# Expert weights: another half chunk loaded ahead, more 4 MB pairs, and the residual added elsewhere

**Trace summary.** One profiled execution on the slowest core, in us unless ns is written; L12 is line 12 of the kernel. 1 busy time (PEld: TensorE's weight loads), 2 busy tenths in 40 slices (PEclk: granted clock), 3 DMA queues, 4 the chain that ended last, 5 costly groups with the idle time before them and its releaser, 6 DMA issues.

```text
span 1085.9 us, 19193 instructions
## 1 busy us (share of the span) xinstructions
PE 1021.0 (94%) x8222; PEld 679.0 (63%) x8222; DVE 334.0 (31%) x938; ACT 118.7 (11%) x281; POOL 6.2 (1%) x15
## 2 busy tenths in 40 slices
PE   6999999999999999998989898986999998999997
PEld 3868546666666666666656565644666665656664
DVE  1487734213132222131313131310313131313233
ACT  2114522000000000001000000000000000000002
POOL 0000001000000000000000000000000000000000
PEclk9999999999999999999999999997999999999999
DMA  9999969999999999999999999999999999999994
GB/s 374 397 422 389 425 267 416 421 418 401 428 436 425 430 436 432 429 433 432 430 433 432 435 427 432 435 427 430 431 431 427 436 430 431 433 422 427 425 426 187
DMA packets 30063, 450.59 MB, mean 415 GB/s; under 512 B 4489, under 2 KB 7229, under 8 KB 9277
## 3 DMA queue, kind: packets, MB, share of 16 engines
q1 hardware_dynamic: 28900, 447.56, 97.2%
q10 hardware_dynamic: 1112, 2.31, 0.6%
HBM read 448.39 MB, written 1.47 MB: 414 GB/s over the span
## 4 chain that ended last, share of the span: by engine, by line
PE 63%; DMA 33%; issue 2%; DVE 1%; SPq 0%; ACT 0%; DVEq 0%
DMA ring<-w_experts 31%; PE bank L1343 28%; PE bank L1426 14%; PE bank L1054 4%; PE bank L1298 4%; PE bank L1289 3%; PE bank L1175 2%; DMA ring<-w_head 2%; PE bank L1310 1%; PE bank L1104 1%; PE bank L1339 1%; PE bank L1399 0%; PE bank L1118 0%; PE bank L1129 0%; PE bank L1144 0%
## 5 line engine op out<-in xcount | busy, mean ns | idle before, releaser
L1343 PE MATMUL bank<-ring,late 128*64 128x256 f32 x4064 | 475.1, 382 | 29.7 <-DMA ring<-w_experts 15.9
L1343 PEld LDWEIGHTS bank<-ring,late 128*64 128x64 f32 x4064 | 285.4, 137 | 174.7 <-issue 29.4
L1426 PE MATMUL bank<-ring,late 128*64 128x256 f32 x2048 | 238.0, 383 | 16.7 <-DMA ring<-w_experts 16.7
L1426 PEld LDWEIGHTS bank<-ring,late 128*64 128x64 f32 x2048 | 142.5, 137 | 100.1 <-issue 27.1
L893 DVE TENSOR_TENSOR late<-bank,gates 64x256 f32<-64x256 f32 x128 | 54.0, 422 | 170.7 <-PE bank L1426 169.9
L913 DVE TENSOR_SCALAR late<-bank 128x256 f32<-128x256 f32 x64 | 27.2, 424 | 225.7 <-PE bank L1343 225.7
L906 DVE TENSOR_SCALAR late<-bank 128x512 f32<-128x512 f32 x32 | 22.1, 691 | 212.8 <-PE bank L1343 212.8
L583 ACT ACTIVATE late<-late 128x512 f32<-128x512 f32 x32 | 20.2, 630 | 501.8 <-DVE late L906 501.8
L1289 PEld LDWEIGHTS bank<-late,x_rows 128*128 128x128 f32 x544 | 62.0, 192 | 7.0 <-issue 6.2
L1289 PE MATMUL bank<-late,x_rows 128*128 128x128 f32 x544 | 65.3, 278 | 0.0
L1298 PE MATMUL bank<-late 128*128 128x256 f32 x256 | 61.1, 393 | 0.0
(11 more groups left out here) (181 smaller groups left out, 438.0 us busy)
## 6 DMA issues: line engine op xcount, KB each, us to landing
ring<-w_experts SPq DMA_DIRECT2D x72, 4096.0 KB, 29.1
ring<-w_experts SPq DMA_DIRECT2D x41, 2048.0 KB, 24.8
ring<-w_head SPq DMA_DIRECT2D x36, 1024.0 KB, 17.9
ring<-w_experts SPq DMA_DIRECT2D x12, 1024.0 KB, 8.7
late<-bias_lines SPq DMA_DIRECT2D x2, 1024.0 KB, 22.0
ahead<-w_experts SPq DMA_DIRECT2D x1, 2048.0 KB, 24.5
x_rows<-x SPq DMA_DIRECT2D x2, 512.0 KB, 4.8
gates<-b_ada_row SPq DMA_DIRECT2D x2, 512.0 KB, 18.5
```

The lines of the kernel that those rows point to most:

```text
L1343: last = pe.matmul(to[half * SLOTS:(half + 1) * SLOTS, c * QW:(c + 1) * QW], xT_e[:, e // 2 % 2, k, odd * SLOTS:(odd + 1) * SLOTS], weight ...
L1426: last = pe.matmul(to[rows * SLOTS:(rows + 1) * SLOTS, :], actT[:, blk * P + part * SLOTS:blk * P + (part + 1) * SLOTS], ring[:, n % RING, ...
```

**Starting point.**

- median of 3 runs: 1088.59 us
- the profiled execution: its time / its span: 1087.63 us / 1085.9 us
- TensorE (PE) matmul busy: 1021.0 us (94%)
- VectorE / ScalarE busy: 334.0 us (31%) / 118.7 us (11%)
- HBM read, rate over the span: 448.39 MB, 414 GB/s
- the chain that ended last: PE 63%, DMA 33%, issue 2%
- expert loads of 4 MB / 2 MB / 1 MB into the ring: 72 / 41 / 12
- TensorE waiting for expert weights: 32.6 us in 29 waits (16.7 + 15.9)

**Reference program.**

```python
x = x + gate_a * (o @ w_out[l] + b_out[l])
h = rmsnorm(x, g_ffn[l]) * (1 + scale_f) + shift_f
x = x + gate_f * moe_ffn(h, ...)          # then the final rmsnorm(x, g_final)

# moe_ffn: top-4 of 32, softmax over the four
for e in range(N_EXPERTS):
    gu = t @ w_gate_up[e] + b_gate_up[e]                       # 1024 -> 2048
    g = jnp.minimum(gu[:, :D_FF], SWIGLU_LIMIT)
    u = jnp.clip(gu[:, D_FF:], -SWIGLU_LIMIT, SWIGLU_LIMIT)
    y = ((u + 1) * (g * jax.nn.sigmoid(SWIGLU_ALPHA * g))) @ w_down[e] + b_down[e]
    out = out + combine[:, e:e + 1] * y
```

**Change tried.**

- `SINGLE_FIRST` becomes (0, 1) and `SINGLE_LAST` (0, 2, 3): experts three and four of the first pass and expert two of the last are loaded in pairs of 4 MB.
- The first half (1 MB) of the last pass's second chunk is loaded into four spare strips (`ahead_first`: two in `work`, a new tile, and the end of `late`), issued on SyncE's queue ahead of the sixth chunk of the first pass, once attention is done. In the last pass only the other half of that chunk is loaded.
- The strips that two modulation chunks used in `work` move to `hT`.
- The four matmuls that add the residual are made in one place, between the loop over passes 1 to 4 and what follows it.

```diff
-SINGLE_FIRST, SINGLE_LAST = (0, 1, 2, 3), (0, 1, 2, 3)
+SINGLE_FIRST, SINGLE_LAST = (0, 1), (0, 2, 3)
...
+        gate_strips = [hT[:, 2 * i:2 * i + 2, :].rearrange("p k n -> p (k n)") for i in range(2)]
+        ahead_spare = sb("ahead_spare", [P, CW])
+        ahead_first = work[:, D:D + CW], work[:, D + CW:2 * D], ahead_spare[:, :], late[:, 8192:8704]
...
+            elif closing and n == PRE + 1:
+                eng.wait_ge(ahead_first_in, 16 * 3)
...
-        def all_rounds(eng, body, begin=0):
+        def all_rounds(eng, body, begin=0, between=None):
...
                 body(p, p)
+            if between is not None:
+                between()
             eng.wait_ge(routed, 1)
...
+                        if opening and n == PRE + 5:
+                            sp.wait_ge(o_ready, NH)
+                            second = LAST * (EPB * CPE // GROUP), 1
+                            sp.dma_start(work[:, D:2 * D], w_experts[second[0], :, second[1], 0:2 * CW]
+                                         ).then_inc(ahead_first_in, 16)
+                            for k in (2, 3):
+                                sp.dma_start(ahead_first[k], w_experts[second[0], :, second[1], k * CW:(k + 1) * CW]
+                                             ).then_inc(ahead_first_in, 16)
                         if closing and n == PRE:
                             continue
+                        if closing and n == PRE + 1:
+                            sp.wait_ge(half_used, it * (2 * EPB * CPE) + 2 * (n + 1 - RING))
+                            sp.dma_start(ring[:, n % RING, HT:KT].rearrange("p k n -> p (k n)"),
+                                         w_experts[group, :, at, HT * CW:KT * CW].rearrange("a p n -> p (a n)")
+                                         ).then_inc(half_in[n % RING][1], 16)
+                            continue
...
-                    weights = ahead[:, :, :] if closing and n == PRE else ring[:, n % RING]
+                    weights = [(ahead if closing and n == PRE else ring[:, n % RING])[:, k, :] for k in range(KT)]
+                    if closing and n == PRE + 1:
+                        weights[0:HT] = ahead_first
...
+                        if k == HT and closing and n == PRE + 1:
+                            pe.wait_ge(half_in[n % RING][1], SECOND_HALVES)
...
-            def add_x1(t, c):
-
-                cols = slice(c * CW, (c + 1) * CW)
-                pe.matmul(total[t][c][:, :], ident[:, :], x_rows[:, t, cols], start=False, stop=False)
+            def add_x1():
+
+                for t in range(TT):
+                    for c in range(2):
+                        pe.matmul(total[t][c][:, :], ident[:, :], x_rows[:, t, c * CW:(c + 1) * CW],
+                                  start=False, stop=False)
...
-                    if closing and e < 2:
-                        for t in range(TT):
-                            add_x1(t, e)
...
-            bodies = all_rounds(pe, experts, begin=1)
+            bodies = all_rounds(pe, experts, begin=1, between=add_x1)
```

More of the change, by code:

```diff
@@ L141, in build @@
         bgu_cut = work[:, CW:CW + 3 * CW // 2].bitcast(BF16).rearrange("p (a n) -> p a n", a=3)
-        gate_strips = work[:, D:D + CW], work[:, D + CW:2 * D]
         prob_flat = prob[:, :, :].rearrange("p a n -> p (a n)")
@@ L176, in build @@
         combT = piece(S)[0:NE, :]
-        assert used[0] <= 8704
+        assert used[0] <= 8192
         logit, left = route[:, :, 0:40], route[:, :, 40:76]
@@ L189, in build @@
         line_out, bias_in, b_out_in = sem("line_out"), sem("bias_in"), sem("b_out_in")
-        bias_first_in, ahead_in = sem("bias_first_in"), sem("ahead_in")
+        bias_first_in, ahead_in, ahead_first_in = sem("bias_first_in"), sem("ahead_in"), sem("ahead_first_in")
         bdown_ready, first_columns, row_scale = sem("bdown_ready"), sem("first_columns"), sem("row_scale")
@@ L251, in wait_weights @@
             elif opening and (n - PRE) // CPE in SINGLE_FIRST or closing and (n - PRE) // CPE in SINGLE_LAST:
-                eng.wait_ge(half_in[n % RING][0], 16 * slot_loads(n, closing))
+                eng.wait_ge(half_in[n % RING][0], 16 * (slot_loads(n, closing) - (closing and n % RING == (PRE + 1) % RING)))
         def wait_half(eng, n, hf, it=None):
@@ L1311, in turn_act @@
                 last.then_inc(act_turned, 1)
+            SECOND_HALVES = 16 * ((PRE - 1 - (PRE + 1) % RING) // RING + 3)
             def wait_second_half(n):
@@ L1344, in products @@
                                              xT_e[:, e // 2 % 2, k, odd * SLOTS:(odd + 1) * SLOTS],
-                                             weights[:, k, half * QW:(half + 1) * QW],
+                                             weights[k][:, half * QW:(half + 1) * QW],
                                              start=(k == 0), stop=(k == KT - 1))
```

**Forecast.** The prediction took the weight stream to bound the middle of the kernel and TensorE the closing pass after 958.6 us. It summed -3.8 + 0.7 = -3.1 us to 1085.4 us, between 1083.0 and 1088.5 us.

**Outcome.** Run time stayed within half a per cent, down by 0.30%.

| | before | after |
|---|---|---|
| median of 7 runs | 1088.95 us | 1085.05 us (1083.62 to 1086.51) |
| ratio, 95% interval | 1 | 0.9970 (0.9956 to 0.9985) |
| span of the profiled execution | 1085.9 us | 1081.9 us |
| loads of 4 MB / 2 MB / 1 MB into the ring | 72 / 41 / 12 | 81 / 22 / 13 |

The kernel became 0.30% faster, 3.3 us by the ratio (1.6 to 4.8 us).

A forecast was written before the change was run, and what follows sets the result against it.

The forecast's parts named there:

- The closing pass is TensorE's, and loses 3.8 us: From 958.6 to 1075.9 us the chain runs through TensorE alone; moving two residual additions of 1.91 us out saves 3.8 us.
- The residual's matmuls cost nothing behind the fifth pass: TensorE idles for most of 730 to 745 us; the stream-bound stretch after it lets TensorE make up the 3.8 us.
- The half chunk ahead saves nothing by itself but keeps the chain TensorE's: 1 MB loaded in an early DMA gap takes 2.4 us off the closing stream; no saving alone, but TensorE stays the limit.
- the margin: In the closing pass, transfers run out near 1068 us, some 6 us before the last half chunk is multiplied.
- The pairs cost about 0.7 us net: First-pass 4 MB loads: perhaps 1 us gained over two experts, 1 to 2 us lost awaiting two slots; +0.7 us in the sum.
- The way to slower: Each first-pass pair finds the queue empty, the stream loses about 6 us, the time becomes 1091 us; chance of slower 0.08.

**Why the prediction was right, and where it missed.**

The forecast was 1085.4 us (1088.59 - 3.1 comes to 1085.5), the kernel took 1085.05 us. The main cause: TensorE's chain in the last pass became 3.7 us shorter by the four matmuls that add the residual, and the transfers of that pass became some 2.5 us shorter by the 1 MB that had been loaded before, so that they could follow. With the residual put back into the last pass, and all else of the change kept, the kernel took 1088.88 us, 0.14% more than before. With only the move of the residual it took 1086.64 us, 0.10% less. With the move and the half chunk ahead, but not the pairs, it took 1083.72 us, 0.35% less. The whole change took 1085.05 us, 0.30% less than before.

The traces show the two limits side by side. The table starts at the end of the last long DMA piece in the chain that ended last. Each row is one profiled execution. The last 1 MB load lands at its issue plus its time to landing (1042.2 + 30.7 = 1072.9 us in the kernel before). The 16 matmuls of the last half chunk come after it and take 1.95 us.

| residual, half chunk ahead, new pairs | start, us | last load lands | weight matmuls end |
|---|---|---|---|
| in the last pass, no, no (before) | 958.63 | 114.3 us later | 117.29 us later |
| in the last pass, yes, yes | 959.01 | 111.7 | 117.30 |
| moved, no, no | 958.94 | 114.2 | 116.15 |
| moved, no, yes | 959.94 | 114.0 | 115.98 |
| moved, yes, yes (the whole change) | 958.37 | 111.5 | 113.58 |
| moved, yes, no | 959.11 | 111.7 | 113.66 |

The half chunk ahead takes 2.3 to 2.8 us off the transfers. With the residual in the last pass that changes nothing, as TensorE is not done before 117.3 us. With the residual moved but no half chunk ahead, the last load lands at 114.0 to 114.2 us, and with its 1.95 us of matmuls the end is at 116.0 to 116.2 us. Only with both does it come to 113.6 us, where TensorE and the transfers end together.

**The closing pass is TensorE's, and loses 3.8 us: right.** From the end of the last long DMA piece to the end of the last weight matmuls the kernel before took 1075.92 - 958.63 = 117.29 us, the changed one 1071.95 - 958.37 = 113.58 us, 3.71 us less. The four matmuls take 3.70 us where they stand now.

**The residual's matmuls cost nothing behind the fifth pass: right in the profiled execution, and about 1 us at most in the others.** TensorE stands still there between two loops. From the end of that pass's matmuls to the first of the next expert it was 12.42 us before and 12.35 us in the changed kernel, with the residual's 3.70 us inside. In the three other kernels with the move it was 12.9 to 13.4 us, and with the residual put back 12.15 us. By the last long DMA piece of the chain that difference is lost among others: it ended at 958.4 to 959.9 us with the move and at 958.6 and 959.0 us without it. The stream does not stop in the pause: 427 GB/s at 730 to 745 us.

**The half chunk ahead saves nothing by itself but keeps the chain TensorE's: right, and more needed than the prediction's numbers made it.** The step that missed is the margin: "its transfers run out near 1068 us, some 6 us before the last half chunk is multiplied". 1068 us was worked out from a mean: 64% of the 16 DMA engines' time in 1065 to 1070 us. But the end of the stream is drawn out. The kernel before, in finer stretches (us, busy of PE, PEld, DVE, ACT, POOL, granted PE clock, mean busy share of the DMA engines, GB/s):

```profile
1066.00:1068.00 2.00, 2.00 (x21) 1.08 (x17) 0.00 (x0) 0.38 (x1) 0.00 (x0) 1.00 0.60 242
1068.00:1070.00 2.00, 2.00 (x20) 1.09 (x16) 0.85 (x2) 0.00 (x0) 0.00 (x0) 1.00 0.55 229
...
1071.00:1072.00 1.00, 1.00 (x12) 0.71 (x10) 0.00 (x0) 0.97 (x2) 0.00 (x0) 1.00 0.06 25
1072.00:1073.00 1.00, 1.00 (x14) 0.64 (x12) 0.47 (x2) 0.00 (x0) 0.00 (x0) 1.00 0.02 8
1073.00:1074.00 1.00, 1.00 (x12) 0.67 (x10) 0.37 (x1) 0.00 (x0) 0.00 (x0) 1.00 0.00 0
```

Transfers still trickle at 1072 to 1073 us, and the last load lands at 1072.9 us. Its matmuls ended at 1075.92 us, so they began at about 1074.0 us: the margin was about 1 us, not 6. The kernel with the move alone shows the same from the other side: its last half chunk was released by a load at 1073.1 us, TensorE's matmuls waited 1.85 us for weights in its last 15 us, and the gain was 1.1 us of 3.8. By the prediction's margin the move alone would have brought all of it. The forecast still came out, because the half chunk ahead, put in as a safeguard, gave back what the margin lacked, and no more: in the changed kernel the last load lands at 1069.9 us and its matmuls begin at about 1070.0 us. Between 1020 and 1076 us its weight loads wait 0.3 and 0.2 us for weights, its matmuls not at all. That the half chunk was just large enough is luck.

**The pairs cost about 0.7 us net: their shape right, their size not settled.** The forecast weighed a gain of 1 us against a cost of 1 to 2 us, and no row gave either size. A pair waits for two free slots: the first new pair was issued at 192.43 us, where the first single load of the same expert had gone out at 188.81 us, and the stream fell to 338 GB/s at 186 to 196 us (428 before). At 245 to 265 us it ran at 437 instead of 387 GB/s. Over 186 to 280 us that is 414 against 415 GB/s. In the last pass the larger loads were not faster: its first 60 us ran at 427 GB/s with one expert in pairs and with none. From 300 to 700 us, where both kernels load pairs, it is 431 GB/s. The Trainium skill, "DMA: Bandwidth & Descriptors", Specifications, gives the fabric's ceiling as 435 GB/s; the 431 GB/s here agree (a short stretch can read a little higher, as the 437 GB/s above), and leave a larger load next to nothing to gain. The Trainium skill, "Perfetto Trace Analysis", DMA Optimizations, says that "Larger DMA sizes saturate HBM bandwidth better", with 2 KB grown to 4 or 8 KB as its example; from 2 to 4 MB no run here shows it, taken over 186 to 280 us or over those 60 us of the last pass. The whole change without the pairs was at 0.9965 of the kernel before and with them at 0.9970, and the move without the half chunk at 0.9990 without and 0.9999 with pairs: both differences point to a small cost of the pairs, and in both the intervals overlap. The traces do not settle it either: the last long DMA piece ended at 958.4, 959.0 and 959.9 us with the pairs and at 958.6, 958.9 and 959.1 us without.

One difference stays open: with the half chunk and the pairs but without the move the kernel was 0.14% slower than before, and its trace shows 0.4 us of that, all of it ahead of 959 us.

**The way to slower did not happen.** It had each pair find the queue empty and lose 6 us; the stream fell behind near 190 us, and had made it up by 280 us.

**What to carry to other kernels.**

When the engine and the stream finish a stage within a microsecond or two of each other, shorten both at once: taking 3.7 us of matmuls out of the last pass alone was worth 1.1 us here, taking 1 MB out of its loads (with the pairs) nothing, and both together 3.8 us without the pairs. Work that has no place of its own, like adding a residual to an accumulator, belongs in a pause that the engine has anyhow, before a stretch that another resource bounds. Read a stream's end from the landing of its last load, or from stretches of 1 us, not from the mean busy share of 16 DMA engines over a longer stretch.

**What the runs showed of the hardware.**

The end of a long stream is drawn out: in the kernel before the mean busy share of the 16 DMA engines fell from 0.95 (1064 to 1066 us) to 0.60 (1066 to 1068 us) and reached zero only at 1073 us, and in the kernel with the move alone TensorE got its last half chunk only at 1073.1 us, when the mean share had been below 0.2 for 3 us. Which of the engines end late is not shown, as the profile gives their mean. And the pause between two loops (12.4 us without a matmul in the kernel before) takes up TensorE work nearly whole: with 3.7 us put at its start it was 12.4 to 13.4 us long in four kernels, against 12.2 and 12.4 us in the two without.
